# Cached values requested and multiplied by quarters of a batch, in a decoder step with paged attention and experts

**Profile.** One profiled execution on the slowest core, in us unless ns is written; L12 is line 12 of the kernel. 1 busy time (PEld: TensorE's weight loads), 2 busy tenths in 40 slices (PEclk: granted clock), 3 DMA queues, 4 the chain that ended last, 5 costly groups with the idle time before them and its releaser, 6 DMA issues.

```text
span 1762.5 us, 19302 instructions
## 1 busy us (share of the span) xinstructions
PE 1386.7 (79%) x6269; PEld 579.3 (33%) x6269; DVE 469.3 (27%) x944; ACT 226.6 (13%) x450; POOL 119.4 (7%) x214
## 2 busy tenths in 40 slices
PE   3988755865644896999988889898988889898850
PEld 2536544532322654333222222222222222222210
DVE  1266786531321224511111111111110111111104
ACT  1104323321211001000000000000000000000001
POOL 0000001032231000000000000000000000000003
PEclk7998886886876796999999999999999999999985
DMA  9220016588675424799999999999999999999964
GB/s 387 80 96 1 1 64 198 173 305 287 226 284 186 167 96 149 278 418 417 420 416 420 417 419 418 418 419 416 419 416 420 418 418 419 417 420 416 419 272 140
DMA packets 124912, 536.24 MB, mean 304 GB/s; under 512 B 20865, under 2 KB 21602, under 8 KB 89026
## 3 DMA queue, kind: packets, MB, share of 16 engines
q1 hardware_dynamic: 97698, 476.22, 66.9%
q0 software_dynamic: 15920, 51.66, 8.3%
q10 hardware_dynamic: 11248, 7.81, 1.5%
HBM read 519.76 MB, written 15.88 MB: 304 GB/s over the span
## 4 chain that ended last, share of the span: by engine, by line
DMA 31%; PE 28%; SPq 18%; DVE 9%; issue 8%; POOLq 3%; POOL 1%; ACT 1%; ACTq 0%; DVEq 0%
PE psum L838 27%; DMA ring<-in_w_gate_up 16%; SPq L474 9%; DMA ring<-in_w_down 9%; SPq L469 8%; DMA ring<-in_cache_v 3%; POOLq L420 2%; DMA ring<-in_w_in 2%; PE psum L841 1%; POOL ring L421 1%; DMA arena<-in_b_down 1%; DVE ring L1412 1%; DVE arena L1752 1%; DVE ring L1413 1%; POOLq L421 0%
## 5 line engine op out<-in xcount | busy, mean ns | idle before, releaser
L838 PE MATMUL psum<-ring,arena 128*64 128x512 f32 (+3 forms) x3472 | 873.6, 600 | 119.9 <-DMA ring<-in_w_down 70.1
L838 PEld LDWEIGHTS psum<-ring,arena 128*64 128x64 f32 (+2 forms) x3472 | 257.7, 140 | 688.0 <-issue 410.5
L838 PE MATMUL psum<-arena,ring 128*128 128x288 f32 (+2 forms) x560 | 151.6, 428 | 108.0 <-DMA ring<-in_cache_v 92.5
L838 PE MATMUL psum<-arena 128*64 128x512 f32 (+6 forms) x896 | 177.1, 547 | 37.8 <-ACT ring L592 30.1
L838 PEld LDWEIGHTS psum<-arena,ring 128*128 128x128 f32 (+1 forms) x560 | 106.5, 204 | 141.5 <-issue 97.8
L1688 DVE TENSOR_SCALAR arena<-cst,arena 128x64 f32<-128x64 f32 x105 | 20.3, 251 | 434.5 <-PE psum L838 434.2
L1696 DVE COPY arena<-psum 128x512 f32<-128x512 f32 x34 | 23.5, 692 | 390.3 <-PE psum L838 387.9
L838 PEld LDWEIGHTS psum<-arena 128*64 128x64 f32 (+2 forms) x896 | 76.6, 156 | 126.9 <-issue 81.2
L794 POOL DMA_DIRECT2D expert_rows<-arena x66 | 34.4, 522 | 1123.9 <-ACT arena L737 1121.7
L841 PE MATMUL psum<-cst,arena 128*128 128x128 f32 (+2 forms) x410 | 67.8, 294 | 50.3 <-DVE arena L1267 15.4
L421 POOL DMA_DIRECT2D ring<-in_cache_v x128 | 70.0, 547 | 492.8 <-issue 492.8
(11 more groups left out here) (243 smaller groups left out, 613.1 us busy)
## 6 DMA issues: line engine op xcount, KB each, us to landing
ring<-in_w_gate_up SPq DMA_DIRECT2D x264, 1024.0 KB, 21.1
ring<-in_w_down SPq DMA_DIRECT2D x132, 1024.0 KB, 26.0
ring<-in_cache_k SPq DMA_DIRECT2D x128, 256.0 KB, 5.2
ring<-in_cache_v POOLq DMA_DIRECT2D x128, 256.0 KB, 5.2
expert_rows<-arena POOLq DMA_DIRECT2D x66, 128.0 KB, 5.6
ring<-in_w_in SPq DMA_DIRECT2D x8, 1024.0 KB, 23.6
ring<-in_w_gate SPq DMA_DIRECT2D x8, 1024.0 KB, 21.2
expert_rows<-arena POOLq DMA_DIRECT2D x1, 4608.0 KB, 36.0
```

The source lines that it names most:

```text
L838: return nc.tensor.matmul(out, lhsT=a, rhs=b, start=start, stop=stop, skip_group_check=True)
```

**Timings so far.**

- time, median of 3 runs (lowest to highest): 1766.57 us (1763.52 to 1768.93)
- the profiled execution: time / span: 1765.35 us / 1762.5 us
- TensorE matmul busy (share of the span): 1386.7 us (79%)
- VectorE / ScalarE / GpSimd busy: 469.3 us / 226.6 us / 119.4 us
- mean granted TensorE clock (1 is full): 0.91
- moved by DMA; mean over the span: 536.24 MB; 304 GB/s
- value pages: requests, KB each, median us to landing: 128, 256.0, 5.2
- key pages: requests, KB each, median us to landing: 128, 256.0, 5.2

**Task.**

```python
def diff_attend(q, q_pos, k_segs, v_segs, kpos_segs, lam):
    for k, kp in zip(k_segs, kpos_segs):              # cached keys, then new keys
        s = jnp.einsum('bqhcd,bkhcd->bhcqk', q, k) * scale
        causal = kp[None, :] <= q_pos[:, None]
        scores.append(jnp.where(causal[None, None, None], s, NEG_INF))
    p = jax.nn.softmax(jnp.concatenate(scores, axis=-1), axis=-1)
    w = p[:, :, 0] - lam * p[:, :, 1]
    for v in v_segs:                                  # cached values, then new values
        outs.append(jnp.einsum('bhqk,bkhe->bqhe', w[..., off:off + n], v))
    return sum(outs)
```

**Change tried.** The requests for the values are reordered: slot 4 + j now holds page j of each of the four groups, and is asked for again when quarter j of the product is done. `values` is split into four quarters, each of which waits for its own four pages; on TensorE the four still follow one another at the same place. The new keys' scores of head h are written on tile h of four (32 rows each), with no sum over the heads in one tile, so the new keys' operations run over 128 rows in place of 32, and their product with the new values is four 128-column matmuls behind the third quarter in place of one 512-column matmul ahead of the first.

```diff
+    on_tile = np.full((4, H, 2, NS, NB, NSMP), NEG)
+    for g in range(4):
+        on_tile[g, g] = m[g]
+    put("newmask", on_tile.reshape(4 * H * QC, NB * NSMP))
...
-            sp.wait_ge(s_pvd, NB)
+            sp.wait_ge(s_pvd, 4 * NB)
...
-                nc.scalar.activation(E[0:32, 512:544], snw[:, i * NSMP:(i + 1) * NSMP], ACT.Exp, scale=SCALE,
-                                     bias=nbias[0:32, i:i + 1], accum_out=esum_new[:, i:i + 1])
+                nc.scalar.activation(E[:, 512:544], snw[:, i * NSMP:(i + 1) * NSMP], ACT.Exp, scale=SCALE,
+                                     bias=nbias[:, i:i + 1], accum_out=esum_new[:, i:i + 1])
...
             for b in range(NB):
-                if b:
-                    pool.wait_ge(s_pvd, b)
-                for g in range(4):
-                    four_pages(pool, cv, b, g, 4 + g, s_vpool[g])
+                for j in range(4):
+                    if b:
+                        pool.wait_ge(s_pvd, 4 * (b - 1) + j + 1)
+                    for g in range(4):
+                        page_in(pool, cv, b, 4 * g + j, 4 + j, g, s_vpool[j])
...
-                        last = mm(psum[0:32, 3, b * NSMP:(b + 1) * NSMP], qp[:, h, b, :], kT[:, h, SEQ:T], h == 0, h == H - 1)
+                        last = mm(psum[32 * h:32 * h + 32, 3, b * NSMP:(b + 1) * NSMP], qp[:, h, b, :], kT[:, h, SEQ:T], True, True)
...
-                tr(psum[0:NSMP, 7, 0:32], E[0:32, 512:544], 32)
+                tr(psum[0:NSMP, 7, 0:P], E[:, 512:544])
...
-            def values(i):
-                pe.wait_ge(s_pT, i + 1)
-                if i:
-                    pe.wait_ge(s_pvs, i)
+            def values(i, j):
+                if j == 0:
+                    pe.wait_ge(s_pT, i + 1)
+                    if i:
+                        pe.wait_ge(s_pvs, i)
+                pe.wait_ge(s_vpool[j], 64 * (i + 1))
                 for g in range(4):
-                    pe.wait_ge(s_vpool[g], 64 * (i + 1))
-                mm(psum[0:32, 5, :], pT[0:NSMP, 512:544], vt[0:NSMP, 2, :], True, False)
-                for j in range(4):
+                    last = mm(psum[32 * g:32 * g + 32, 5, :], pT[:, j * P + 32 * g:j * P + 32 * g + 32],
+                              ring[:, 4 + j, g * 512:(g + 1) * 512], j == 0, j == 3)
+                if j == 2:
                     for g in range(4):
-                        last = mm(psum[32 * g:32 * g + 32, 5, :], pT[:, j * P + 32 * g:j * P + 32 * g + 32],
-                                  ring[:, 4 + g, j * 512:(j + 1) * 512], j == 0 and g > 0, j == 3)
+                        mm(psum[32 * g:32 * g + 32, 5, g * P:(g + 1) * P], pT[0:NSMP, 512 + 32 * g:544 + 32 * g],
+                           vt[0:NSMP, 2, g * P:(g + 1) * P], False, False)
                 last.then_inc(s_pvd, 1)
...
                 if i:
-                    values(i - 1)
+                    for j in range(4):
+                        values(i - 1, j)
...
-                    v.wait_ge(s_pvd, i)
-                CP(pT[0:NSMP, 512:544], psum[0:NSMP, 7, 0:32])
+                    v.wait_ge(s_pvd, 4 * i)
+                CP(pT[0:NSMP, 512:640], psum[0:NSMP, 7, 0:P])
```

More of the change, by code:

```diff
@@ L111, in constants @@
             m[:, :, q, b, (key // NS == b) & (key % NS <= q)] = 0
-    put("newmask", m.reshape(H * QC, NB * NSMP))
+    on_tile = np.full((4, H, 2, NS, NB, NSMP), NEG)
+    for g in range(4):
+        on_tile[g, g] = m[g]
+    put("newmask", on_tile.reshape(4 * H * QC, NB * NSMP))
     put("ones", np.ones((P, 128)))
@@ L269, in build @@
         qp = at(6912, H, NB, H * QC)
-        E = ring[:, 9, 0:640]
-        pT = ring[:, 9, 640:1184]
+        E = ring[:, 9, 0:544]
+        pT = ring[:, 9, 544:1184]
         head_sq = ring[:, 9, 1184:1696]
         o_sq, o_rms = ring[:, 9, 1184:1312], ring[:, 9, 1312:1440]
-        snw = ring[0:32, 9, 1696:1952]
+        snw = ring[:, 9, 1696:1952]
         PV = ring[:, 10:12, :].rearrange("p s n -> p (s n)").rearrange("p (b n) -> p b n", b=NB)
@@ L277, in build @@
         smax, nbias, esum = (at(sm + 8 * i, NB) for i in range(3))
-        esum_new, smax_new = at(sm + 24, NB, n=32), at(sm + 32, NB, n=32)
+        esum_new, smax_new = at(sm + 24, NB), at(sm + 32, NB)
         tmax, tsum = at(sm + 40, 32, n=NB), at(sm + 72, 32, n=NB)
@@ L415, in build, with page_in @@
         xin = [xp[0:128, :], xp[128:256, :], xs]
-        def four_pages(eng, cache, b, g, s, done):
-            for j in range(4):
-                page = eng.value_load(pages[0:1, b * NPG + 4 * g + j:b * NPG + 4 * g + j + 1], min_val=0, max_val=159)
-                eng.dma_start(ring[:, s, j * 512:(j + 1) * 512],
-                              cache[ds(page, 1), :, :].rearrange("o p n -> p (o n)")).then_inc(done, 16)
+        def page_in(eng, cache, b, page, s, place, done):
+            page = eng.value_load(pages[0:1, b * NPG + page:b * NPG + page + 1], min_val=0, max_val=159)
+            eng.dma_start(ring[:, s, place * 512:(place + 1) * 512],
+                          cache[ds(page, 1), :, :].rearrange("o p n -> p (o n)")).then_inc(done, 16)
         @block.sync
@@ L444, in keys @@
                     sp.wait_ge(s_ktv, 8 * (b - 1) + 2 * g + 2)
-                four_pages(sp, ck, b, g, g, loaded[g])
+                for j in range(4):
+                    page_in(sp, ck, b, 4 * g + j, g, j, loaded[g])
             for g in range(4):
@@ L1066, in _ @@
             glu(3)
-            values(NB - 1)
+            for j in range(4):
+                values(NB - 1, j)
             pe.wait_ge(s_cT, 1)
@@ L1515, in max_of @@
                 step(nc.vector.tensor_reduce(smax[:, i:i + 1], psum[:, 3, :], AX.X, ALU.max))
-                step(TT(smax[0:32, i:i + 1], smax[0:32, i:i + 1], smax_new[:, i:i + 1], ALU.max))
+                step(TT(smax[:, i:i + 1], smax[:, i:i + 1], smax_new[:, i:i + 1], ALU.max))
                 TS(nbias[:, i:i + 1], smax[:, i:i + 1], -SCALE, None, ALU.mult).then_inc(s_nbias, 1)
@@ L1521, in turned_exps @@
                 if i:
-                    v.wait_ge(s_pvd, i)
-                CP(pT[0:NSMP, 512:544], psum[0:NSMP, 7, 0:32])
+                    v.wait_ge(s_pvd, 4 * i)
+                CP(pT[0:NSMP, 512:640], psum[0:NSMP, 7, 0:P])
                 CP(pT[:, 0:512], psum[:, 4, :]).then_inc(s_pT, 1)
             def values_out(i):
-                v.wait_ge(s_pvd, i + 1)
+                v.wait_ge(s_pvd, 4 * i + 4)
                 CP(PV[:, i, :], psum[:, 5, :]).then_inc(s_pvs, 1)
@@ L1541, in _ @@
                     v.wait_ge(s_new, 1)
-                    step(TT(snw, psum[0:32, 3, 0:NB * NSMP], C("newmask", 32), ALU.add))
+                    step(TT(snw, psum[:, 3, 0:NB * NSMP], C("newmask"), ALU.add))
                     v.sem_inc(s_newread, 1)
@@ L1559, in _ @@
             v.wait_ge(s_ex, NB)
-            step(TT(esum[0:32, :], esum[0:32, :], esum_new, ALU.add))
+            step(TT(esum, esum, esum_new, ALU.add))
             v.sem_inc(s_stat, 1)
```

**After the run.** Run time went down by 3.9%.

The changed kernel takes 1696.48 us (median of 4 runs, 1695.79 to 1699.84), where the kernel before took 1765.40 us beside it (4 runs). The ratio is 0.9611, with a 95% interval from 0.9590 to 0.9632: 68.9 us faster. The profiled execution took 1699.84 us, with a span of 1698.2 us.

A forecast was written before the change was run, and what follows sets the result against it. The order of cached values was taken as the bound: a batch falls from 33.0 to 23.5 us (transfer floor 21.5 plus some 2), 9.5 us less for each of seven, 66 us, giving 1700 us, 8 times in 10 between 1682 and 1727.

The forecast's parts named there:

- bound by a loop: Cached values in the steady batch: next pages requested only after the whole product; 13.75 us wait in 33.0 us a batch.
- the highest of three floors: Floors for one batch: TensorE's work 19.3 us, GpSimd's issuing 18.7 us, transfers of 8.4 MB 21.5 us, the highest.
- 2 us above the floor: Batch put at 23.5 us, some 2 us above the transfers' floor, as both streams start and stop with releases.
- 66 us less in seven batches: Steady batches: 9.5 us less for each of seven, 66 us.
- The rate of 385 to 393 GB/s: Rate seen when keys and values flow together, giving 21.5 us for a batch's 32 pages of 256 KB.
- nearly all of it would: Stages behind start earlier by the same amount, expert weights being requested as ring slots free; nearly all reaches the end.
- The quarters' landings in series: Strongest way to a slower kernel: 4 x 6.3 = 25 us of waiting in place of 13.75, about 1846 us; slower 0.04.
- extra work of below 1 us a batch: Wider transposes and copies, four small products for the new keys instead of one: below 1 us a batch, inside the margin.

**Why the prediction was right.**

**What bounded the kernel.** It was said that the stage is bound by a loop: GpSimd asked for the next batch's value pages only after the whole product, and the product waited for all of them. This is shown, and the opening of this loop is the main cause of the 68.9 us: TensorE's wait for value pages fell from 92.5 to 21.0 us. With the early request alone (pages asked for again quarter by quarter, the product still waiting for all sixteen), the kernel took 1729.3 us; with the product by quarters alone, the requests still held to its end, 1729.6 us; with both, 1696.5 us; with neither, 1766.0 us. Each alone shortens the loop to 26.8 and 26.6 us a batch by the rows of its timeline, and in each GpSimd still stands idle for about 9 us a batch. With both, a request no longer waits for a whole product nor a product for all its pages. The idle time of GpSimd ahead of the first request of a batch, summed over the last six batches, follows: 90.2 us before, 57.1 us with the early request alone, 55.6 us with the product by quarters alone, 31.6 us with both.

**The floor that is left.** It was said that the transfers are the highest of three floors: TensorE 19.3 us, GpSimd 18.7 us, transfers 21.5 us a batch. That GpSimd's issuing is not the bound is shown, and that the traffic of the keys has a part in it: with half of the key pages of seven batches left out and GpSimd's requests as they were, the batch fell from 23.8 to 20.5 us, and TensorE's 17.6 us of waiting for keys vanished. That it is the rate of the transfers, and not another cost of the key requests, fits the shares of the engines below, but was not tested by itself. The trace gives the sharing in the DMA view of the changed kernel, 360 to 480 us (queue, packets, MB, share of 16 engines):

```profile
q1 hardware_dynamic: 11843, 22.52, 52.1%
q0 software_dynamic: 6536, 21.43, 48.7%
```

SyncE's requests (q1: keys and, from 466 us on, four of weights) and the value requests (q0) fill the same 16 engines between them. The Trainium skill, page "DMA: Bandwidth & Descriptors", section "Issuing engines are not separate DMA queues", states that transfers run on the same engines whichever engine asked for them; the trace agrees, with 52.1% and 48.7%. So what the values gained was taken in part from the keys, whose wait rose from 1.2 to 17.6 us; the prediction named no wait for keys. And late keys hold up the values in turn: of the 31.6 us that GpSimd still stood idle, 30.4 us lie in four of the six batches, each time ahead of a product whose key transposes had waited for keys (5.01, 4.01, 1.58 and 4.60 us). With half of the key pages left out the 31.6 us fell to 11.3 us.

**The sizes.** The batch was put at 23.5 us, 2 us above the floor, 66 us less in seven batches; measured were 23.8 us and 64.8 us. So the time is right, but how the 23.8 us divide into floor and margin is not shown. The rate of 385 to 393 GB/s was taken from stretches in which both streams flow; between the first and the last copy of the product the changed kernel moved 351 GB/s, and 368 GB/s from 360 to 480 us. These means are what came out, and no limit: with the new keys' layout alone put back, the same bytes moved at 379 GB/s from 360 to 480 us, and a batch took 22.7 us.

**Where the gain shows.** Between the first and the last of the eight copies that VectorE makes of the product, TensorE's idle time fell by 56.0 us (97.5 to 41.5) and its busy time by 8.8 us (134.0 to 125.2), which makes the 64.8 us. These are the windows, of the kernel before and then of the changed one (window and its us; busy us and instructions of PE, PEld, DVE, ACT, POOL; granted TensorE clock; DMA share; GB/s):

```profile
346.30:577.80 231.50, 133.97 (x916) 69.40 (x908) 56.08 (x107) 41.84 (x86) 61.21 (x112) 0.76 0.72 253
```

```profile
342.40:509.10 166.70, 125.17 (x958) 72.90 (x950) 56.18 (x106) 41.98 (x86) 60.11 (x110) 0.87 0.98 351
```

The mean granted clock rose from 0.76 to 0.87, but the three large groups of matmuls, at the same shapes, did not get shorter by it in sum: those with cached values took 7.6 us less (39.1 to 31.5), the scores 4.8 us more (25.3 to 30.1) and the key transposes 5.3 us more (49.9 to 55.2). What fell is the product of the new keys, by 10.0 us (busy us, mean ns):

```profile
L838 PE MATMUL psum<-arena,ring 32*32 32x512 f32 x14 | 13.2, 1041 | 92.5 <-DMA ring<-in_cache_v 92.5
```

```profile
L842 PE MATMUL psum<-arena,ring 32*32 32x128 f32 x56 | 3.2, 299 | 0.0
```

With the new keys' layout alone put back this product took 8.4 us, so by these profiles about half of its fall came without the new layout. The prediction counted neither the fall nor the slower scores and transposes.

**What reaches the end.** It was said that nearly all of it would. Between the profiled executions 64.8 us were won in the stage, and 4.4 us were given back behind it. The 3.9 us ahead of the first copy are for the most part not the change's: 2.7 us of them already stand at the first request for keys (251.2 against 253.9 us). Of the 4.4 us, 3.8 lie between the last copy and the first request for experts' weights (18.4 against 14.6 us). The windows behind the last copy, two of 20 us each, of the kernel before and then of the changed one, show the clock there:

```profile
577.80:597.80 20.00, 13.57 (x77) 12.69 (x77) 4.80 (x7) 1.93 (x3) 0.00 (x0) 0.63 0.76 288
597.80:617.80 20.00, 20.00 (x80) 15.54 (x79) 4.54 (x10) 0.00 (x0) 0.00 (x0) 0.95 0.19 80
```

```profile
509.10:529.10 20.00, 15.87 (x73) 15.45 (x74) 2.22 (x5) 1.93 (x3) 0.00 (x0) 0.50 0.57 215
529.10:549.10 20.00, 17.75 (x67) 13.50 (x66) 5.80 (x10) 0.00 (x0) 0.00 (x0) 0.84 0.36 153
```

The changed kernel has a lower clock in these 40 us (0.50 and 0.84 against 0.63 and 0.95) and gets less done (140 matmuls against 157). This fits the 4.4 us, but that the clock is their cause was not tested. They are no fixed price of an earlier end of the stage: with the new keys' layout alone put back, the stage was no longer (159.0 us from first to last copy, in place of 166.7), the clock in the two windows behind its last copy was 0.63 and 0.94, and the stretch behind the last copy took 1184.9 us. The medians differ by 68.9 us, the profiled executions by 65.5 (1765.35 against 1699.84); the profile of the changed kernel is of its slowest run.

**The way to a slower kernel.** The quarters' landings in series, 25 us a batch, did not appear: TensorE waited for values 21.0 us in all, six times.

**The new keys' layout.** Its operations were counted as extra work of below 1 us a batch. No extra is seen: VectorE and ScalarE are as busy as before (469.5 and 226.6 us, before 469.3 and 226.6), and on TensorE the new keys' product takes 10.0 us less. Of the time no gain is seen either: with the old layout alone put back the median was 1695.8 us, 0.7 us away. These runs spread from 1687.6 to 1707.5 us, so some 10 us either way stay open.

**What to carry to other kernels.**

Where a buffer is asked for again only when its last user is done, and used only when its last part has landed, the use of the whole buffer stands in the loop. Cutting both the release and the use into the same pieces takes most of it out, and each half was worth about half of the gain here. Before counting on the whole wait, work out the next floor from the bytes of all streams that share the transfers: here it was 21.5 us a batch at the rate seen when both streams flow, and the batch came to rest 2.3 us above it. To test such a floor, leave out some of the bytes, and compare the stage, not the total, if the data decide later work.

**What the runs showed of the hardware that was not expected.**

The busy share of the DMA engines does not tell how much they move. In the changed kernel the slices of 400 to 450 us that show the digit 9 moved from 284 to 413 GB/s; the windows from 360 to 480 us have a share of 1.01 at 368 GB/s, and with half of the key pages a share of 0.93 at 323 GB/s. So the full share alone did not show that the transfers bound the stage; leaving key pages out showed at least that their traffic counted.

The same 32-column product runs at two speeds: 16 matmuls took 1.92 us at 427.27 us, behind key transposes without a pause, and 8 took 1.91 us at 433.17 us, behind a wait of 3.97 us. The granted clock was 1.00 from 427.30 to 429.10 us and 0.52 from 433.20 to 435.00 us. That is a factor of two, the ratio of the two clock levels, 2.4 and 1.2 GHz. So a wait can cost more than its own length. Not every wait does: in the same trace 8 such matmuls took 1.06 us behind a wait of 2.15 us.

```profile
385.61 1.06 PE L842 MATMUL psum<-ring 128*32 128x512 f32 x8 [2.15 <-DMA ring<-in_cache_v]
```
